# A two-layer decoder trunk on one core: results of the last expert weighed on ScalarE, a rewritten tail, squares ahead of weight splits, sizes rounded to 64 bytes

## The chip, the cores and the metric

The kernel runs on one core of a Trainium2 chip. The metric is the time of one execution in microseconds (us), here the median of three runs. Engines: PE (TensorE, matmuls), DVE (VectorE), ACT (ScalarE), POOL (GpSimd), SP (SyncE, which issues most DMAs).

## The reference

Input x is 256 tokens of 1024 numbers, in float32. Two layers follow, each of a token mixer (attention of two kinds over one projection) and a feed-forward part; layer 0 has a dense one (width 2816), layer 1 has eight experts, of which each token uses two:

```python
def moe_ffn(h, w_router, w1, w3, w2):
    logits = (h @ w_router).astype(jnp.float32)
    top_v, top_i = lax.top_k(logits, TOP_K)
    top_w = jax.nn.softmax(top_v, axis=-1)
    gates = jnp.sum(jax.nn.one_hot(top_i, N_EXPERTS, dtype=jnp.float32) * top_w[..., None], axis=-2)
    y = jnp.zeros_like(h)
    for e in range(N_EXPERTS):
        y = y + gates[..., e:e + 1].astype(h.dtype) * swiglu(h, w1[e], w3[e], w2[e])
    return y
...
        h = rms_norm(x, g_ffn[l]) * (1.0 + sc_f) + sh_f
...
        x = x + (1.0 + gt_f) * y
    return rms_norm(x, g_final)
```

## The kernel before

Tokens lie in two tiles of 128 partitions. Weights stream from memory in units of 128 x 2048 numbers (1 MB) into a ring of 11 buffers (`raw`). Each float32 unit is split for PE into two parts: ACT writes the rounded part `w_hi` (three buffers, line 473) and DVE the rest `w_lo` in place of `raw` (line 479), each in two halves of 1024 columns. PE then makes three matmuls for every product (lines 1450 to 1452): high x high, high x low, low x high. SP issues the load of a unit when PE has finished the unit 11 before it; ACT splits a unit when PE has finished the unit 3 before it. Every engine runs its own list of instructions in the order in which the program has them, and semaphores join the lists.

A norm whose result is not needed at once ("late": before the dense part, before layer 1, before the experts) goes as follows. ACT squares x by quarters with a running sum (`quarter_squares`, line 645), DVE adds the sums into `ms` (`late_mean`, line 1024), POOL raises `ms` to the power -1/2 (line 613), PE spreads `rstd` into a row (line 1517) behind transposes of x (line 1502), and ACT and DVE scale and split the transposed x (`evac_h`, `late_norm`).

The expert stage takes passes over eight experts (`one_pass` on every engine), each of 128 token slots. A pass has 33 units in 11 blocks; a block j has an A and a B unit (the two halves of the up projection) and the C unit of block j-1 (down). In each block PE transposes the activations of the block before (line 1698), ACT copies them rounded (`expert_aT`, line 821), DVE writes the rest (line 1268), and PE uses both in the down matmuls. DVE's list in a block is: expert_aT, two halves of w_lo, act_f (line 1262), four halves of w_lo.

The results of a pass are written by POOL to memory, `y_scr`, at two places for each token: its first and its second choice. In the last pass SP loads them back as four tiles `results` ahead of units 12, 14, 16 and 18, and DVE adds one of them into x at the end of each of blocks 6 to 9 (`take_results`, lines 1377 and 1378): results x weight x gate_f, then x + that.

The last pass's own results stay in two PSUM banks and go through the tail: ACT rounds them (`y_hi`, line 901), DVE writes the rest (`y_lo`, line 1421), PE spreads them from slots to tokens in four pieces (lines 1803, 1804), DVE weighs each piece (line 1429) and adds it to x (line 1434), ACT squares x (line 906). Then come `ms`, POOL's power, and the scaling of the output: DVE tile 0 (line 1442), ACT tile 1 (line 911) over a product that DVE made beforehand (line 1439). SP stores the two tiles (line 572).

Of the kernel before, what the change touches and what calls it, by code (L numbers as in the profile page):

```python
# [29 lines left out]
P = 128  # L30
# [118 lines left out]
def build(nc, x_in, pos_in, pos_cols, consts_in, cols_in, b_ada, diff_lambda, g_final, w_static, w_moe, out):  # L149
# [20 lines left out]
    with ExitStack() as ctx:  # L170
# [6 lines left out]
        def size(shape, dt=F32):  # L177
            n = 2 if dt == BF16 else 4
            for s in shape[1:]:
                n *= s  # L180
            return (n + 31) // 32 * 32
# [187 lines left out]
        y_hi_ready, y_lo_ready, scattered, tail_scaled = (sem(n) for n in ("y_hi_ready", "y_lo_ready", "scattered", "tail_scaled"))  # L369
        y_ready, y_zeroed, y_written, home_sum, home_ready, results_in, g_scaled, out_act = (sem(n) for n in ("y_ready", "y_zeroed", "y_written", "home_sum", "home_ready", "results_in", "g_scaled", "out_act"))  # L370
# [130 lines left out]
        def _(sp):  # L501
# [39 lines left out]
            def expert_units(p, expert, last=False):  # L541
                for r in range(UPP):
                    if last and r in (12, 14, 16, 18):
                        if r == 12:
                            sp.wait_ge(xn_stored, 16)
                            sp.wait_ge(y_written, p * 16 + 16)
                        a = (r - 12) // 2
                        sp.dma_start(results[:, a, :], y_scr[a * P:(a + 1) * P, :]).then_inc(results_in, 16)
# [21 lines left out]
            for t in range(TILES):  # L570
                sp.wait_ge(final_ready if t == 0 else out_act, 1)
                sp.dma_start(out[0, t * P:(t + 1) * P, :], xn[:, t, :]).then_inc(stored, 16)
            sp.wait_ge(stored, 16 * TILES)
# [3 lines left out]
        def _(pool):  # L577
# [3 lines left out]
            for (kind, l), r in rms.items():  # L581
                if kind == "final":
# [24 lines left out]
                    pool.wait_ge(moe_in_x, 3)  # L607
                    nc.gpsimd.tensor_tensor(ms[:, rms[("final", 1)], 4:6], neg_half[:, 0:2], neg_half[:, 0:2], ALU.mult)
# [16 lines left out]
        def _(act):  # L625
# [113 lines left out]
            def layer_attention(l):  # L739
# [8 lines left out]
                else:  # L748
                    act_hi(act, split_unit(h0 + 2))
                    quarter_squares(("h", 1), [(FFN_ADDED - 3 + 2 * t + half, t, half) for t in range(TILES) for half in range(2)])  # L750
# [45 lines left out]
                for i in range(3 if l == 0 else 0):  # L796
# [4 lines left out]
                quarter_squares(("f", l), [(WO_ADDED[l][half] - 1 + t, t, half) for half in range(2) for t in range(TILES)])  # L801
                evac_h("f", l)
# [63 lines left out]
            def one_pass(p, last):  # L866
# [7 lines left out]
                for j in range(BLOCKS):  # L874
# [13 lines left out]
                    if not last and j == 8:  # L888
                        evac_gathered(p + 1)
                if not last:  # L890
# [8 lines left out]
            act.wait_ge(unit_done, Unit(ffn_index[("C", BLOCKS - 1)], n_last).done)  # L899
            for b in range(2):  # L900
                nc.scalar.activation(y_hi[:, b * NB:(b + 1) * NB], bank[b], ACT.Copy).then_inc(y_hi_ready, 1)
# [9 lines left out]
            nc.scalar.activation(xn[:, 1, :], xn[:, 1, :], ACT.Copy, scale=rstd[:, rms[("final", 1)], 1:2]).then_inc(out_act, 1)  # L911
# [3 lines left out]
        def _(dve):  # L915
# [235 lines left out]
            def layer_attention(l):  # L1151
                h0 = split_of[("in", l, 0, 0)]
                if l == 1:
                    late_mean("h", 1)
                    dve_lo(dve, split_unit(h0 + 2))
# [8 lines left out]
                if l == 1:  # L1164
                    late_norm("h", 1)
                for i in range(4 if l == 0 else 0):
# [61 lines left out]
                if l == 0:  # L1228
                    dve_lo(dve, split_unit(H_WO[l] + 6))
# [5 lines left out]
                late_norm("f", l)  # L1235
                if l == 1:
# [136 lines left out]
            def take_results(a):  # L1373

                k, t = a // TILES, a % TILES
                dve.wait_ge(results_in, 16 * (a + 1))
                link(nc.vector.scalar_tensor_tensor(results[:, a, :], results[:, a, :], top_w[:, t, 2 + k:3 + k], gate_f[:], ALU.mult, ALU.mult))
                mark(nc.vector.tensor_tensor(x[:, t, :], x[:, t, :], results[:, a, :], ALU.add))

            def one_pass(p, last):  # L1380
# [3 lines left out]
                for j in range(BLOCKS):  # L1384
# [21 lines left out]
                    if last and 6 <= j < 10:  # L1406
                        take_results(j - 6)
# [9 lines left out]
            one_pass(n_last, True)  # L1417
            for b in range(2):
                dve.wait_ge(y_hi_ready, b + 1)
                cs = slice(b * NB, (b + 1) * NB)  # L1420
                nc.vector.tensor_tensor(y_lo[:, cs], bank[b], y_hi[:, cs].bitcast(F32), ALU.subtract).then_inc(y_lo_ready, 1)
            dve.wait_ge(dve_step, steps_done[0])
            for i in range(5):
                if i < 4:
                    t, cs = i // 2, slice((i % 2) * NB, (i % 2 + 1) * NB)
                    dve.wait_ge(scattered, i + 1)
                    if i >= 2:
                        dve.wait_ge(moe_in_x, i - 1)
                    nc.vector.scalar_tensor_tensor(tmp[:, i % 2, :], bank[5 + i % 3], gate_t[:, t, bass.ds(n_pass, 1)], gate_f[:, cs],
                                                   ALU.mult, ALU.mult).then_inc(tail_scaled, 1)  # L1430
                if i:
                    t, cs = (i - 1) // 2, slice(((i - 1) % 2) * NB, ((i - 1) % 2 + 1) * NB)
                    dve.wait_ge(tail_scaled, i)
                    nc.vector.tensor_tensor(x[:, t, cs], x[:, t, cs], tmp[:, (i - 1) % 2, :], ALU.add).then_inc(moe_in_x, 1)

            dve.wait_ge(gate_a_row, 48)
            dve.wait_ge(moe_in_x, 4)
            late_mean("final", 1)
            nc.vector.tensor_tensor(xn[:, 1, :], x[:, 1, :], gate_a[:], ALU.mult).then_inc(g_scaled, 1)
# [512 lines left out]
```

## Time and profile before

| | before |
|---|---|
| median of three runs | 1412.59 us (1412.36 to 1412.98) |
| the profiled execution: its time, its span | 1414.55 us, 1412.7 us |
| PE busy | 1324.0 us (94%) |
| PE weight loads busy | 1037.9 us (73%) |
| DVE busy | 1042.9 us (74%) |
| ACT busy | 879.2 us (62%) |
| POOL busy | 33.1 us |
| moved by DMA | 413.80 MB, mean 293 GB/s |
| chain that ended last | PE 83%, DVE 8%, issue 4%, ACT 2%, DMA 2% |

The span runs from the first to the last instruction; the execution's own time has some 2 us around it. A busy share is an average over stages with different limits, so the stages are read one by one, in the rows below. In a timeline each row has its start, its duration, the engine, the line, what it writes and reads, and in brackets the idle time of the engine before it, with what ended it. Rows with a count (x2) stand for instructions that follow one another.

### The profile page before, as it was taken

Reading aid. Unit: us, or ns where it says so; the run is one execution under the profiler, and the core shown is the slowest. Engines: PE = TensorE matmul, PEld = TensorE weight load, DVE = VectorE, ACT = ScalarE, POOL = GpSimd, SP = SyncE. Lnnn points to the kernel's source line nnn. Section 1 sums busy time; section 2 is a strip of 40 time slices with the busy share of each in tenths; the row PEclk is TensorE's granted clock in tenths of the full one; section 3 lists DMA queues with packets and bytes.
Section 4 is the critical chain, followed back from the end, with each engine's and each line's share of the span. In section 5 each row is a group of like instructions: output and inputs, shape, how many; then the busy total and the mean of one; then the engine's idle time right before and its main releaser. Section 6 shows DMA issues by size and latency. Waiting matters only on the chain.

```text
span 1412.7 us, 19574 instructions
## 1 busy us (share of the span) xinstructions
PE 1324.0 (94%) x6317; PEld 1037.9 (73%) x6317; DVE 1042.9 (74%) x1439; ACT 879.2 (62%) x1347; POOL 33.1 (2%) x53
## 2 busy tenths in 40 slices
PE   4999889999989998689999999999999999999994
PEld 1876667677768867568877787788788777877873
DVE  5644654444455456679899899888998998998896
ACT  2645543334335455457877777878778778778773
POOL 0000000000000000000000000000000000000000
PEclk9999989999998996779999999999999999999998
DMA  9966834867644560349999999999999999999960
GB/s 367 388 234 272 299 132 175 325 241 273 251 136 157 203 269 4 145 168 363 369 371 362 361 380 362 371 371 369 370 364 369 371 363 356 386 366 354 421 245 30
DMA packets 66003, 413.80 MB, mean 293 GB/s; under 512 B 6944, under 2 KB 13344, under 8 KB 18976
## 3 DMA queue, kind: packets, MB, share of 16 engines
q1 hardware_dynamic: 63520, 404.22, 74.9%
q0 software_dynamic: 2160, 7.87, 1.5%
q10 hardware_dynamic: 272, 1.05, 0.2%
q8 instruction: 30, 0.49, 0.1%
q14 instruction: 21, 0.17, 0.0%
HBM read 403.93 MB, written 9.18 MB: 292 GB/s over the span
## 4 chain that ended last, share of the span: by engine, by line
PE 83%; DVE 8%; issue 4%; ACT 2%; DMA 2%; SPq 0%; DVEq 0%; POOL 0%; POOLq 0%; ACTq 0%
PE bank L1450 24%; PE bank L1452 24%; PE bank L1451 24%; DVE w_lo L479 3%; PE bank L1468 2%; DMA raw<-in_w_static 2%; PE bank L1564 2%; PE bank L1698 2%; PE bank L1502 1%; PE bank L1593 1%; ACT w_hi L473 1%; PE bank L1577 1%; PE bank L1848 0%; PE bank L1494 0%; DVE act_f L1262 0%
## 5 line engine op out<-in xcount | busy, mean ns | idle before, releaser
L479 DVE TENSOR_TENSOR w_lo<-raw,w_hi 128x1024 fp32r<-128x1024 f32 (+2 forms) x662 | 764.7, 1206 | 140.3 <-ACT w_hi L473 140.0
L473 ACT ACTIVATE w_hi<-raw 128x1024 fp32r<-128x1024 f32 (+2 forms) x662 | 650.1, 1042 | 72.7 <-PE bank L1452 71.8
L1450 PE MATMUL bank<-w_hi,xg_hi 128*128 128x512 f32 x704 | 288.1, 409 | 4.1 <-DVE xg_lo L1366 4.1
L1452 PE MATMUL bank<-w_hi,xg_lo 128*128 128x512 f32 x704 | 279.6, 397 | 0.0
L1451 PE MATMUL bank<-w_lo,xg_hi 128*128 128x512 f32 x704 | 279.2, 397 | 0.0
L1450 PE MATMUL bank<-w_hi,TH 128*128 128x512 f32 (+2 forms) x400 | 158.2, 395 | 2.9 <-ACT TH L683 1.8
L1452 PEld LDWEIGHTS bank<-w_hi,xg_lo 128*128 128x128 f32 x704 | 132.9, 189 | 31.9
L1450 PEld LDWEIGHTS bank<-w_hi,xg_hi 128*128 128x128 f32 x704 | 133.0, 189 | 31.6 <-issue 4.2
L1451 PE MATMUL bank<-w_lo,TH 128*128 128x512 f32 (+2 forms) x400 | 154.7, 387 | 0.0
L1452 PE MATMUL bank<-w_hi,TL 128*128 128x512 f32 (+2 forms) x400 | 154.7, 387 | 0.0
L1451 PEld LDWEIGHTS bank<-w_lo,xg_hi 128*128 128x128 f32 x704 | 133.3, 189 | 27.6
L1450 PE MATMUL bank<-w_hi,expert_aT 128*128 128x512 f32 x352 | 140.9, 400 | 6.6 <-DVE expert_aT L1268 6.6
L1452 PE MATMUL bank<-w_hi,expert_aT 128*128 128x512 f32 x352 | 139.2, 396 | 0.0
L1451 PE MATMUL bank<-w_lo,expert_aT 128*128 128x512 f32 x352 | 139.1, 395 | 0.0
L821 ACT ACTIVATE expert_aT<-bank 128x256 fp32r<-128x256 f32 x88 | 34.2, 388 | 113.9 <-PE bank L1698 113.9
L815 ACT ACTIVATE silu<-bank 128x256 f32<-128x256 f32 x110 | 41.2, 385 | 90.9 <-PE bank L1452 90.9
L1450 PEld LDWEIGHTS bank<-w_hi,TH 128*128 128x128 f32 x400 | 78.0, 195 | 26.6 <-issue 12.8
L1452 PEld LDWEIGHTS bank<-w_hi,TL 128*128 128x128 f32 x400 | 77.6, 194 | 14.0
L1451 PEld LDWEIGHTS bank<-w_lo,TH 128*128 128x128 f32 x400 | 78.1, 195 | 12.7
L1450 PEld LDWEIGHTS bank<-w_hi,expert_aT 128*128 128x128 f32 x352 | 66.1, 188 | 26.5 <-issue 11.4
L1452 PEld LDWEIGHTS bank<-w_hi,expert_aT 128*128 128x128 f32 x352 | 66.1, 188 | 16.0
L1451 PEld LDWEIGHTS bank<-w_lo,expert_aT 128*128 128x128 f32 x352 | 66.2, 188 | 15.1
(290 smaller groups left out, 1193.8 us busy)
## 6 DMA issues: line engine op xcount, KB each, us to landing
raw<-in_w_moe SPq DMA_DIRECT2D x264, 1024.0 KB, 4.9
raw<-in_w_static SPq DMA_DIRECT2D x103, 1024.0 KB, 6.2
raw<-in_w_static SPq DMA_DIRECT2D x8, 576.0 KB, 6.7
raw<-in_w_static SPq DMA_DIRECT2D x4, 768.0 KB, 15.6
y_scr<-consts SPq DMA_DIRECT2D x4, 512.0 KB, 9.2
results<-y_scr SPq DMA_DIRECT2D x4, 512.0 KB, 8.9
x<-in_x SPq DMA_DIRECT2D x1, 1024.0 KB, 7.8
gate_a<-in_b_ada SPq DMA_DIRECT2D x2, 512.0 KB, 8.9
```

The source lines that it names most:

```text
L473: nc.scalar.activation(w_hi[:, u.hi_slot, hs], raw[:, u.slot, cs], ACT.Copy).then_inc(hi_ready, 1)
L479: nc.vector.tensor_tensor(w_lo[:, u.slot, cs], raw[:, u.slot, cs], w_hi[:, u.hi_slot, hs].bitcast(F32), ALU.subtract).then_inc(lo_ready, 1)
L815: nc.scalar.activation(silu[:, t, :], b[:, 0:FB], ACT.Silu).then_inc(silu_done, 1)
L821: nc.scalar.activation(aT[tiles][0][:, j % 2, 0:w], b[:, 0:w], ACT.Copy).then_inc(aT_hi_ready, 1)
L1450: nc.tensor.matmul(dst, hi, wh, start=first, stop=False)
L1451: nc.tensor.matmul(dst, hi, wl, start=False, stop=False)
L1452: return nc.tensor.matmul(dst, lo, wh, start=False, stop=last)
L1468: ins = nc.tensor.matmul(ADA[32 * g:32 * g + 32, :], cond_rep[:, k, :], raw[:, u.slot, g * NB:(g + 1) * NB], start=(k == 0), stop=(k == AD ...
L1502: ins = nc.tensor.transpose(bank[4 + f % 3][0:rows, i * P:(i + 1) * P], src, ident)
L1564: ins = nc.tensor.matmul(dst, q_[:, hh * SEQ + t * P:hh * SEQ + (t + 1) * P], k_[:, hh * SEQ:hh * SEQ + n], start=True, stop=True)
L1577: ins = nc.tensor.transpose(bank[3 + s % 2][:, i * P:(i + 1) * P], probs[:, s % 3, hh, k * P:(k + 1) * P], ident)
L1698: ins = nc.tensor.transpose(b[:, i * P:(i + 1) * P], act_f[:, t, c * P:(c + 1) * P], ident)
```

## The change

Sizes of tiles in SBUF are rounded up to 64 instead of 32 bytes, so that most tiles behind `cols` move. In the last pass SP loads the four results ahead of units 12, 13, 14 and 15, in the order second choice, first choice of tile 0, then of tile 1; ACT multiplies the second-choice tiles by their weight at the end of blocks 4 and 5, and DVE needs three operations a tile, one at the end of each of blocks 4 to 9. In the tail DVE first multiplies the two banks by gate_f (into a buffer that is free by then), ACT and DVE split that product, and DVE adds each spread piece to x in one operation. A small multiplication on POOL ahead of its last power is gone. The last product with g_final covers half a tile and stands ahead of `ms`; the output leaves in three stores. Before layer 1, ACT's squares stand ahead of a unit's split; before the dense part, ahead of one of three; DVE's part of those splits goes behind the norm.

```diff
-            return (n + 31) // 32 * 32
+            return (n + 63) // 64 * 64
...
@@ SP, the last pass
-                    if last and r in (12, 14, 16, 18):
+                    if last and r in (12, 13, 14, 15):
...
-                        a = (r - 12) // 2
+                        a = (TILES, 0, TILES + 1, 1)[r - 12]
                         sp.dma_start(results[:, a, :], y_scr[a * P:(a + 1) * P, :]).then_inc(results_in, 16)
@@ SP, the stores
-            for t in range(TILES):
-                sp.wait_ge(final_ready if t == 0 else out_act, 1)
-                sp.dma_start(out[0, t * P:(t + 1) * P, :], xn[:, t, :]).then_inc(stored, 16)
-            sp.wait_ge(stored, 16 * TILES)
+            for ready, n, t, cs in ((out_act, 1, 1, slice(0, NB)), (final_ready, 1, 0, slice(0, D)), (final_ready, 2, 1, slice(NB, D))):
+                sp.wait_ge(ready, n)
+                sp.dma_start(out[0, t * P:(t + 1) * P, cs], xn[:, t, cs]).then_inc(stored, 16)
+            sp.wait_ge(stored, 16 * 3)
@@ POOL, ahead of the last power
-                    pool.wait_ge(moe_in_x, 3)
-                    nc.gpsimd.tensor_tensor(ms[:, rms[("final", 1)], 4:6], neg_half[:, 0:2], neg_half[:, 0:2], ALU.mult)
@@ ACT, before layer 1 and before the dense part
+                    quarter_squares(("h", 1), [(FFN_ADDED - 3 + 2 * t + half, t, half) for t in range(TILES) for half in range(2)])
                     act_hi(act, split_unit(h0 + 2))
-                    quarter_squares(("h", 1), [(FFN_ADDED - 3 + 2 * t + half, t, half) for t in range(TILES) for half in range(2)])
...
-                for i in range(3 if l == 0 else 0):
+                for i in range(2 if l == 0 else 0):
                     act_hi(act, split_unit(H_WO[l] + 4 + i))
...
                 quarter_squares(("f", l), [(WO_ADDED[l][half] - 1 + t, t, half) for half in range(2) for t in range(TILES)])
+                if l == 0:
+                    act_hi(act, split_unit(H_WO[l] + 6))
                 evac_h("f", l)
@@ ACT, the last pass and the tail
+                    if last and j in (4, 5):
+                        t = j - 4
+                        act.wait_ge(results_in, 16 * (2 * t + 1))
+                        nc.scalar.activation(results[:, TILES + t, :], results[:, TILES + t, :], ACT.Copy, scale=top_w[:, t, 3:4]).then_inc(weighed, 1)
...
-            act.wait_ge(unit_done, Unit(ffn_index[("C", BLOCKS - 1)], n_last).done)
             for b in range(2):
-                nc.scalar.activation(y_hi[:, b * NB:(b + 1) * NB], bank[b], ACT.Copy).then_inc(y_hi_ready, 1)
+                act.wait_ge(y_gated, b + 1)
+                nc.scalar.activation(y_hi[:, b * NB:(b + 1) * NB], xg32[:, 4 * b:4 * b + 4, :].rearrange("p c s -> p (c s)"), ACT.Copy).then_inc(y_hi_ready, 1)
...
-            nc.scalar.activation(xn[:, 1, :], xn[:, 1, :], ACT.Copy, scale=rstd[:, rms[("final", 1)], 1:2]).then_inc(out_act, 1)
+            nc.scalar.activation(xn[:, 1, 0:NB], xn[:, 1, 0:NB], ACT.Copy, scale=rstd[:, rms[("final", 1)], 1:2]).then_inc(out_act, 1)
@@ DVE, the two norms
                     late_mean("h", 1)
-                    dve_lo(dve, split_unit(h0 + 2))
...
                     late_norm("h", 1)
+                    dve_lo(dve, split_unit(h0 + 2))
...
                 late_mean("f", l)
-                if l == 0:
-                    dve_lo(dve, split_unit(H_WO[l] + 6))
...
                 late_norm("f", l)
+                if l == 0:
+                    dve_lo(dve, split_unit(H_WO[l] + 6))
@@ DVE, the results
-            def take_results(a):
-
-                k, t = a // TILES, a % TILES
-                dve.wait_ge(results_in, 16 * (a + 1))
-                link(nc.vector.scalar_tensor_tensor(results[:, a, :], results[:, a, :], top_w[:, t, 2 + k:3 + k], gate_f[:], ALU.mult, ALU.mult))
-                mark(nc.vector.tensor_tensor(x[:, t, :], x[:, t, :], results[:, a, :], ALU.add))
+            def take_results(i):
+
+                t = i // 3
+                own = results[:, t, :]
+                if i % 3 == 0:
+                    dve.wait_ge(results_in, 16 * (2 * t + 2))
+                    dve.wait_ge(weighed, t + 1)
+                    mark(nc.vector.scalar_tensor_tensor(own, own, top_w[:, t, 2:3], results[:, TILES + t, :], ALU.mult, ALU.add))
+                elif i % 3 == 1:
+                    dve.wait_ge(dve_step, steps_done[0])
+                    mark(nc.vector.tensor_tensor(own, own, gate_f[:], ALU.mult))
+                else:
+                    dve.wait_ge(dve_step, steps_done[0])
+                    mark(nc.vector.tensor_tensor(x[:, t, :], x[:, t, :], own, ALU.add))
...
-                    if last and 6 <= j < 10:
-                        take_results(j - 6)
+                    if last and 4 <= j < 10:
+                        take_results(j - 4)
@@ DVE, the tail
+            gated = [xg32[:, 4 * b:4 * b + 4, :].rearrange("p c s -> p (c s)") for b in range(2)]
+            dve.wait_ge(unit_done, Unit(ffn_index[("C", BLOCKS - 1)], n_last).done)
+            for b in range(2):
+                nc.vector.tensor_tensor(gated[b], bank[b], gate_f[:, b * NB:(b + 1) * NB], ALU.mult).then_inc(y_gated, 1)
...
-                nc.vector.tensor_tensor(y_lo[:, cs], bank[b], y_hi[:, cs].bitcast(F32), ALU.subtract).then_inc(y_lo_ready, 1)
+                nc.vector.tensor_tensor(y_lo[:, cs], gated[b], y_hi[:, cs].bitcast(F32), ALU.subtract).then_inc(y_lo_ready, 1)
...
-            for i in range(5):
-                if i < 4:
-                    t, cs = i // 2, slice((i % 2) * NB, (i % 2 + 1) * NB)
-                    dve.wait_ge(scattered, i + 1)
-                    if i >= 2:
-                        dve.wait_ge(moe_in_x, i - 1)
-                    nc.vector.scalar_tensor_tensor(tmp[:, i % 2, :], bank[5 + i % 3], gate_t[:, t, bass.ds(n_pass, 1)], gate_f[:, cs],
-                                                   ALU.mult, ALU.mult).then_inc(tail_scaled, 1)
-                if i:
-                    t, cs = (i - 1) // 2, slice(((i - 1) % 2) * NB, ((i - 1) % 2 + 1) * NB)
-                    dve.wait_ge(tail_scaled, i)
-                    nc.vector.tensor_tensor(x[:, t, cs], x[:, t, cs], tmp[:, (i - 1) % 2, :], ALU.add).then_inc(moe_in_x, 1)
+            for i in range(4):
+                t, cs = i // 2, slice((i % 2) * NB, (i % 2 + 1) * NB)
+                dve.wait_ge(scattered, i + 1)
+                nc.vector.scalar_tensor_tensor(x[:, t, cs], bank[5 + i % 3], gate_t[:, t, bass.ds(n_pass, 1)], x[:, t, cs],
+                                               ALU.mult, ALU.add).then_inc(moe_in_x, 1)
...
+            nc.vector.tensor_tensor(xn[:, 1, 0:NB], x[:, 1, 0:NB], gate_a[:, 0:NB], ALU.mult).then_inc(g_scaled, 1)
             late_mean("final", 1)
-            nc.vector.tensor_tensor(xn[:, 1, :], x[:, 1, :], gate_a[:], ALU.mult).then_inc(g_scaled, 1)
...
             nc.vector.scalar_tensor_tensor(xn[:, 0, :], x[:, 0, :], rstd[:, r, 0:1], gate_a[:], ALU.mult, ALU.mult).then_inc(final_ready, 1)
+            nc.vector.scalar_tensor_tensor(xn[:, 1, NB:], x[:, 1, NB:], rstd[:, r, 1:2], gate_a[:, NB:], ALU.mult, ALU.mult).then_inc(final_ready, 1)
```

PE's list is the same, but for one wait: before it reuses the first bank of the spread pieces it waits for the first sum in x instead of the first weighed piece.

## Rows read from the trace of the kernel before

**Rows 1.** Timeline of PE in the last pass: the transposes of a block, and waits.

```profile
1346.31 0.38 PE L1698 MATMUL bank<-consts,act_f 128*128 128x128 f32 x2
1354.91 0.38 PE L1698 MATMUL bank<-consts,act_f 128*128 128x128 f32 x2
...
1374.14 0.38 PE L1698 MATMUL bank<-consts,act_f 128*128 128x128 f32 x2
1378.38 0.49 PE L1450 MATMUL bank<-w_hi,expert_aT 128*128 128x512 f32 x1 [1.05 <-DVE expert_aT L1268]
1384.07 0.38 PE L1698 MATMUL bank<-consts,act_f 128*128 128x128 f32 x2
1390.83 0.44 PE L1698 MATMUL bank<-consts,act_f 128*128 128x128 f32 x2 [0.87 <-DVE act_f L1262]
```

**Rows 2.** Timeline of ACT (block 5) and DVE (blocks 6 to 8), last pass.

```profile
1338.10 0.39 ACT L821 ACTIVATE expert_aT<-bank 128x256 fp32r<-128x256 f32 x1 [1.48 <-PE bank L1698]
...
1347.14 0.42 DVE L1268 TENSOR_TENSOR expert_aT<-bank,expert_aT 128x256 fp32r<-128x256 f32 x1 [0.16 <-ACT expert_aT L821]
...
1375.37 1.28 DVE L1377 SCALAR_TENSOR_TENSOR results<-results,top_w,gate_f 128x1024 f32<-128x1024 f32 x1
1376.69 1.23 DVE L1378 TENSOR_TENSOR x<-x,results 128x1024 f32<-128x1024 f32 x1
1377.83 0.42 DVE L1268 TENSOR_TENSOR expert_aT<-bank,expert_aT 128x256 fp32r<-128x256 f32 x1
1378.16 2.35 DVE L479 TENSOR_TENSOR w_lo<-raw,w_hi 128x1024 fp32r<-128x1024 f32 x2
```

**Rows 3.** Timeline of the tail, behind the last matmul of the last pass.

```profile
1395.50 1.08 ACT L901 ACTIVATE y_hi<-bank 128x512 fp32r<-128x512 f32 x2 [3.80 <-PE bank L1452]
1396.13 1.29 DVE L1421 TENSOR_TENSOR y_lo<-bank,y_hi 128x512 fp32r<-128x512 f32 x2 [3.98 <-ACT y_hi L901]
...
1397.88 1.41 DVE L1429 SCALAR_TENSOR_TENSOR tmp<-bank,gate_t,gate_f 128x512 f32<-128x512 f32 x2 [0.47 <-PE bank L1804]
...
1403.58 0.61 ACT L906 ACTIVATE results<-x 128x512 f32<-128x512 f32 x1
...
1404.42 0.16 DVE L1024 SCALAR_TENSOR_TENSOR ms<-ssq 128x2 f32<-128x2 f32 x1 [0.90 <-ACT results L906]
1404.50 1.22 DVE L1439 TENSOR_TENSOR xn<-x,gate_a 128x1024 f32<-128x1024 f32 x1
1404.66 1.65 POOL L613 TENSOR_TENSOR rstd<-ms,neg_half 128x2 f32<-128x2 f32 x1 [1.09 <-DVE ms L1024]
1406.34 1.28 DVE L1442 SCALAR_TENSOR_TENSOR xn<-x,rstd,gate_a 128x1024 f32<-128x1024 f32 x1 [0.62 <-POOL rstd L613]
1406.40 1.15 ACT L911 ACTIVATE xn<-xn,rstd 128x1024 f32<-128x1024 f32 x1 [2.12 <-POOL rstd L613]
1407.65 0.82 SPq L572 DMA_DIRECT2D out<-xn  x2
```

**Rows 4.** Instructions that write `out`: the time from issue to landing.

```profile
DMA to landing us min/median/max: 2.7/3.4/4.2
```

**Rows 5.** Timeline of the three late norms: PE before the dense part, POOL later.

```profile
192.90 2.60 PE L1502 MATMUL bank<-consts,x 128*128 128x128 f32 x12 [1.99 <-DVE x L1253]
...
196.40 1.23 PE L1517 MATMUL bank<-consts,rstd 128*128 128x128 f32 x4 [0.90 <-POOL rstd L613]
...
422.18 1.14 POOL L613 TENSOR_TENSOR rstd<-ms,neg_half 128x2 f32<-128x2 f32 x1 [225.84 <-DVE ms L1024]
...
582.53 0.70 POOL L613 TENSOR_TENSOR rstd<-ms,neg_half 128x2 f32<-128x2 f32 x1 [30.54 <-DVE ms L1024]
```

**Rows 6.** Busy time by stretch: length, each engine, PE's granted clock, DMA.

```profile
193.00:193.50 0.50, 0.50 (x4) 0.50 (x5) 0.00 (x0) 0.50 (x3) 0.00 (x0) 0.70 0.00 0
```

**Rows 7.** Costliest groups of instructions: count, busy us, mean ns, idle before.

```profile
L1450 PEld LDWEIGHTS bank<-w_hi,xg_hi 128*128 128x128 f32 x704 | 133.0, 189 | 31.6 <-issue 4.2
...
L1450 PEld LDWEIGHTS bank<-w_hi,TH 128*128 128x128 f32 x400 | 78.0, 195 | 26.6 <-issue 12.8
```

More of the change, by code:

```diff
@@ L368, in build @@
         gathered, xg_evac, xg_split = sem("gathered"), sem("xg_evac"), sem("xg_split")
-        y_hi_ready, y_lo_ready, scattered, tail_scaled = (sem(n) for n in ("y_hi_ready", "y_lo_ready", "scattered", "tail_scaled"))
-        y_ready, y_zeroed, y_written, home_sum, home_ready, results_in, g_scaled, out_act = (sem(n) for n in ("y_ready", "y_zeroed", "y_written", "home_sum", "home_ready", "results_in", "g_scaled", "out_act"))
+        y_hi_ready, y_lo_ready, scattered, y_gated = (sem(n) for n in ("y_hi_ready", "y_lo_ready", "scattered", "y_gated"))
+        y_ready, y_zeroed, y_written, home_sum, home_ready, results_in, weighed, g_scaled, out_act = (sem(n) for n in ("y_ready", "y_zeroed", "y_written", "home_sum", "home_ready", "results_in", "weighed", "g_scaled", "out_act"))
         silu_warm, logits_copied = sem("silu_warm"), sem("logits_copied")
@@ L1801, in scatter @@
                     if i == 3:
-                        pe.wait_ge(tail_scaled, 1)
+                        pe.wait_ge(moe_in_x, 1)
                     nc.tensor.matmul(dst, token_of[:, t * P:(t + 1) * P], y_hi[:, cs], start=True, stop=False)
```

## The prediction

> **What bounds the kernel now.** I began with the page's busy shares and slices: TensorE (PE) is busy 94% of the span, and DMA is near full only in the expert stage. So a gain exists only where PE waits, or after its last matmul. Next I took the waits of PE alone, window by window, then the timelines of the few places that they name. The reader is to see three.
>
> First, the last expert pass. A free block of it takes PE 1354.91 − 1346.31 = 8.60 us [rows 1]. The blocks in which VectorE (DVE) adds results into x take 1384.07 − 1374.14 = 9.93 us, and PE stands 1.05 us for expert_aT. There DVE is the bound: it has no idle time, and the two result operations take 1377.83 − 1375.37 = 2.46 us of its block [rows 2].
>
> Second, the tail: after the last matmul everything is one chain of DVE, ScalarE (ACT), PE, GpSimd (POOL) and the output DMA, from 1395.50 to the end of the span, 1412.7 [rows 3].
>
> Third, the gap before the dense stage: PE stands 0.90 us for rstd [rows 5].
>
> Elsewhere the change touches nothing that PE waits for, and what other engines gain there is worth nothing.
>
> **The last expert.** Without results a DVE block costs 9.93 − 2.46 = 7.47 us. Before, four blocks carry two operations of 1024 columns; now six blocks (4 to 9) carry one. Back to back such an operation costs 1.20 (a scalar_tensor_tensor; its duration 1.28 less the overlap of 0.08) or 1.14 (a tensor_tensor, 1377.83 − 1376.69). The new block is 8.61 to 8.67 us against PE's 8.60: DVE just fits. What decides is the phase. Let T be the start of a block's transposes on PE. In a free block expert_aT starts at T+0.83 (1347.14 − 1346.31 [rows 1, 2]). Where PE stalled it started at T+3.69, and PE stood 1.05 plus 0.18 of restart, so the limit is about T+2.46. One result operation moves it to about T+1.8: 0.16 of idle goes first, the rest is lag. The lag does not grow, since DVE otherwise waits for ACT several times in a block, 1.13 us in all (8.60 − 7.47). So the stalls of blocks 6 to 9 go.
>
> The end: the transposes of block 10 stood at 1384.07; they come at 1354.91 + 3 × 8.60 = 1380.71. From there expert_aT at +1.80, 0.33 to the next instruction (1378.16 − 1377.83), a pair of w_lo halves 2.27 (2.35 less the overlap), act_f 0.42 and 0.05 to PE: the last transposes at 1385.58 instead of 1390.83 [rows 1, 2]. Term: **−5.2 us**. Bounds: −5.7 (PE never waits: T+4.41, from the transposes, 0.2, and 12 + 6 matmuls of (8.60 − 0.2)/36 = 0.233) and −4.4 (DVE's lag passes its limit once, 0.8).
>
> ACT takes two operations over. The nearest row, an activation of 1024 columns with a scale per partition, takes 1.15 us; ACT's idle time at that point is 1.48 us, in block 4, behind token_of [rows 2, 3]. It is hidden, ends some 0.4 us before DVE asks, and without that cover costs at most 1.15, once. On SyncE the four loads move from every second to every unit of 12 to 15. Behind each stand the weight loads; a load is issued when the unit 11 before it is done and split when the unit 3 before it is, 8 units or some 23 us (8.60/3 each) later. I cost them at nothing.
>
> **The tail.** Let E be the end of the last matmul, 1395.47, just ahead of y_hi [rows 3].
> - DVE now first multiplies the bank by gate_f, so y_lo starts at E+1.37 instead of E+0.66: +0.71.
> - Then four operations (bank × gate_t + x) at 0.70 each instead of eight. The last begins ACT's last square at E+6.0 instead of E+8.11 (1403.58 − 1395.47).
> - PE now stands 2.2 us before the scatter. Before the dense stage it stood 2.0 us, resumed at 192.90, and the granted clock fell to its lower level inside the window of 193.0 to 193.5 [rows 5, 6]. I take the fall as the case here: 0.3 us more (a pair of matmuls becomes 0.86 instead of 0.46, half hidden under DVE), E+6.3. If the clock holds, this is 0.
> - ms follows 0.84 us after that square starts, the power on POOL 0.24 after ms [rows 3]. The power took 1.65 us here, with DVE's multiply into xn of 1.22 beside it; 1.14 ahead of layer 1, where w_lo of 576 columns stand beside it; and 0.70 ahead of the router, where DVE has only small work [rows 3, 5]. Now DVE's half multiply runs ahead of ms under the square (some 0.65, as y_lo of the same width, within 0.84), and DVE is still during the power: I take 0.70, bounds 0.70 and 1.65. rstd at E+8.1 instead of E+10.84.
> - DVE finishes tile 0 after 1.28 and the other half tile 0.75 later; ACT's half needs some 0.72. Three stores are issued, at about E+8.9, E+9.4 and E+10.1. Before, two stores were issued at E+12.18 and 0.4 later, and landed after 2.7 and 4.2 us [rows 3, 4]. The second came 1.9 us after the first, so 512 KB take at most 1.9. The new 1 MB starts 3.3 us earlier than the old and ends at E+13.5 by that rate. If part of the 1.9 is the second issue (0.4), it ends at E+12.9. I take E+13.2, plus the 0.45 that follow the landing now.
>
> So the tail is 13.65 instead of 17.23 us: **−3.6 us**, bounds −2.3 (the power still 1.65, store rate 1.9) and −4.4 (clock holds, stores at the faster rate).
>
> Three stores instead of two meet a rule of the Trainium skill ("SBUF — State Buffer", section "The DMA setup-cost knee"): each DMA pays some 2 us whatever its size, so one large transfer beats several. By its formula, as an estimate, the last 256 KB land 2.6 us after their issue, E+12.8, which is 0.4 better than the term above and not a loss: the fixed parts of the three overlap.
>
> **The two norms.** Dense stage: the squares start before the last w_hi instead of behind it, and w_lo follows the norm. The last square then waits for x alone and starts some 0.85 us earlier, and the power loses its neighbour w_lo (0.9): rstd would come at about 194.6 instead of just before 196.40. But PE is in its transposes (192.90, 2.60 us) until 195.5, so only PE's idle 0.90 is won [rows 5]: **−0.9 us**. The moved pair of w_hi lies in ACT's wait for the matmul of rstd; the moved pair of w_lo comes behind the norm, while PE still has two units of 24 matmuls ahead of that one. Without this cover a pair costs up to 2.35 [rows 2]. Bounds −0.9 and 0. The second norm of this kind: its last squares wait for x, not for w_hi; only the power shortens (1.14 to 0.70), and PE's transposes end when rstd arrives. I take **0**, bounds −0.4 and 0.
>
> **Sizes.** 64 instead of 32 bytes moves most tiles behind cols from 32 past a 64-byte line onto one. In the trace, weight loads of xg (off the line) take 189 ns, of TH (on it) 195 ns; both lie under a matmul's spacing of 233 ns [rows 7]. **0**.
>
> **Sum.** −5.2 − 3.6 − 0.9 + 0 + 0 = −9.7 us. The profiled execution took 1414.55 (span 1412.7); the median of the runs is 1412.59, 2.0 less. Its own time would be 1404.9; from the median the forecast is 1402.9.
>
> **Rivals.**
> - *DVE stays the bound of the last pass.* For: 8.67 against 8.60. Against: 1.13 us of waits per free block absorb the operation. If every one of six blocks loses 0.4, it is 2.4 back: 1405.3. Chance 0.10.
> - *The tail gives back.* The power keeps 1.65 us and the stores don't speed up: 1.3 back, 1404.2; with a late clock 1405. Chance 0.11.
> - *POOL's power runs cold*, since the small multiplication ahead of it goes. Against: 0.70 after 30.5 us of idle; 1.14 after 225.8, with DVE beside it [rows 5]. From these rows the worst is 1.65 again, and another such span if code must come first: 1405.5. Chance 0.03. The Trainium skill ("GPSIMD Engine Reference", section "2.1 Instruction dispatch") has the first call of a freshly loaded kernel pay some 6 us; by that, as an estimate, 1408.9. Rows 5 show no such price after long idle.
> - *Slower: alignment hits PE's weight loads.* Some 3,168 loads of xg and expert_aT stand beside matmuls spaced by 233 ns. From 236 ns on, 3 ns × 3,168 = 9.5 us eat the whole gain; at 240 ns it is 21 us, 1424. Against: TH, on the line, takes 195. Chance 0.03.
> - *It doesn't do what it says*: DVE's results and the tail come out as before, only the norm gains: 1411.7. Chance 0.02.
>
> **How the numbers follow.** The forecast (1401.0 to 1404.2) has 0.71. The range reaches over half of the first two rivals: 1400.6 to 1405.4. Faster by over 0.2% (2.8 us, about what can be told from no change) is forecast plus the first three rivals, 0.95; within it 0.02; slower 0.03.
>
> **What would show it.** Right: the last transposes of the last pass near 1384.7 in the new trace (0.9 from the norm); no wait for expert_aT over 0.3 in it; the last two powers near 0.70; stores landing some 13.2 us behind the last matmul. Wrong: blocks of the last pass over 8.8 us, a last power above 1.2, weight loads of xg above 200 ns.

## The result and the profile after

The changed kernel takes 1390.7 us (median of 4 runs, 1386.67 to 1391.86), the kernel before 1412.47 on the same chip: a ratio of 0.9849, 95% interval 0.9825 to 0.9872. The forecast was 1402.9, range 1400.6 to 1405.4. The direction was right and the size was not: 21.8 us were won where 9.7 were forecast, and the time lies below the range. The profiled execution took 1391.16 us (span 1389.3, 23.4 less than before).

The table divides both spans at fixed marks: the transposes of x ahead of the dense part, the cast into xg_hi that begins each expert pass, the last expert matmul, the end of the span.

| stretch of the profiled span | before | after | difference | forecast |
|---|---|---|---|---|
| start to the transposes of x | 192.90 | 192.48 | −0.4 | 0 |
| from there to the first product with TH | 9.65 | 8.55 | −1.1 | −0.9 |
| from there to the first xg_hi | 409.29 | 407.14 | −2.2 | 0 |
| seven expert passes | 677.50 | 667.50 | −10.0 | 0 |
| last pass, to its last matmul | 106.12 | 100.07 | −6.05 | −5.2 |
| tail | 17.24 | 13.56 | −3.7 | −3.6 |

The line that the forecast had at nothing is the seven passes, 1.43 us each. Here are one pass of before and one of after, by stretch: length, busy time of PE, of its weight loads, of DVE, ACT and POOL, then PE's granted clock, the share of DMA and its rate.

```profile
902.00:998.81 96.81, 96.37 (x432) 76.95 (x431) 87.51 (x99) 74.67 (x99) 2.36 (x4) 1.00 0.96 369
```

```profile
894.03:989.43 95.40, 94.95 (x432) 76.98 (x431) 87.39 (x98) 74.62 (x99) 2.35 (x4) 1.00 0.97 374
```

PE is busy but for 0.45 us in both, at the full clock in both, with as many instructions. Weight loads, DVE and ACT take the same time. So no wait went: the matmuls themselves stand closer together. A product here is one such matmul of 128x128 by 512 numbers; its moving operand is w_hi or w_lo, its stationary one, which its weight load reads, is the tile named last in a row (TH, xg_lo, expert_aT). The timeline of PE shows their spacing. First before, two products with TH that lie 24 products apart, and two with xg_lo that lie 9 apart:

```profile
184.63 0.39 PE L1450 MATMUL bank<-w_hi,TH 128*128 128x512 f32 x1
...
190.07 0.39 PE L1450 MATMUL bank<-w_hi,TH 128*128 128x512 f32 x1
...
1285.62 0.40 PE L1452 MATMUL bank<-w_hi,xg_lo 128*128 128x512 f32 x1
...
1287.72 0.40 PE L1452 MATMUL bank<-w_hi,xg_lo 128*128 128x512 f32 x1
```

That is 5.44 / 24 = 226.7 ns a product with TH and 2.10 / 9 = 233.3 ns with xg. After, nine with xg again:

```profile
1271.96 0.39 PE L1462 MATMUL bank<-w_hi,xg_lo 128*128 128x512 f32 x1
...
1274.02 0.39 PE L1462 MATMUL bank<-w_hi,xg_lo 128*128 128x512 f32 x1
```

2.06 / 9 = 228.9 ns. A pass has 396 such products; 1.43 us over 396 are 3.6 ns each. The weight-load row that the prediction looked at did not move at all (189 ns a load in both [rows 7]):

```profile
L1460 PEld LDWEIGHTS bank<-w_hi,xg_hi 128*128 128x128 f32 x704 | 133.1, 189 | 29.2 <-issue 4.5
```

The places that the prediction did work out look as it said in the main. In the last pass these are PE's transposes of four blocks, its last product [rows 1], and DVE's expert_aT of two blocks:

```profile
1331.72 0.38 PE L1708 MATMUL bank<-consts,act_f 128*128 128x128 f32 x2
1340.19 0.38 PE L1708 MATMUL bank<-consts,act_f 128*128 128x128 f32 x2
...
1365.62 0.38 PE L1708 MATMUL bank<-consts,act_f 128*128 128x128 f32 x2
1371.14 0.44 PE L1708 MATMUL bank<-consts,act_f 128*128 128x128 f32 x2 [0.88 <-DVE act_f L1266]
...
1375.34 0.40 PE L1462 MATMUL bank<-w_hi,expert_aT 128*128 128x512 f32 x1
```

```profile
1333.56 0.42 DVE L1272 TENSOR_TENSOR expert_aT<-bank,expert_aT 128x256 fp32r<-128x256 f32 x1
...
1368.06 0.42 DVE L1272 TENSOR_TENSOR expert_aT<-bank,expert_aT 128x256 fp32r<-128x256 f32 x1
```

Blocks take PE 8.47 us (1340.19 − 1331.72; four of them to 1365.62 are 33.90), and the waits for expert_aT in the blocks with results are gone; one of 0.44 at the start of the pass stands in both traces. The last transposes still wait 0.88 for act_f, as they did before (0.87). They come at 1371.14, not near the 1384.7 that the prediction gave as its mark, since the stages ahead of them are shorter. The tail [rows 3]:

```profile
1375.77 1.29 DVE L1433 TENSOR_TENSOR xg<-bank,gate_f 128x512 f32<-128x512 f32 x2 [3.31 <-PE bank L1462]
1377.16 1.29 DVE L1437 TENSOR_TENSOR y_lo<-xg,y_hi 128x512 fp32r<-128x512 f32 x2
1378.00 0.48 PE L1813 MATMUL bank<-y_hi,token_of 128*128 128x512 f32 x1 [2.26 <-DVE y_lo L1437]
1378.92 2.73 DVE L1442 SCALAR_TENSOR_TENSOR x<-bank,gate_t,x 128x512 f32<-128x512 f32 x4 [0.47 <-PE bank L1814]
1381.68 0.63 ACT L910 ACTIVATE results<-x 128x512 f32<-128x512 f32 x1
1382.68 0.72 POOL L611 TENSOR_TENSOR rstd<-ms,neg_half 128x2 f32<-128x2 f32 x1 [98.48 <-DVE ms L1028]
1383.44 1.28 DVE L1451 SCALAR_TENSOR_TENSOR xn<-x,rstd,gate_a 128x1024 f32<-128x1024 f32 x1 [0.84 <-POOL rstd L611]
1384.25 1.54 SPq L572 DMA_DIRECT2D out<-xn  x3
```

With E = 1375.74, y_lo starts at E+1.42 (said: 1.37), the last square at E+5.94 (6.0 if the clock holds), the power takes 0.72 (0.70), and the span ends at E+13.56 (13.65). The norm before the dense part, with the last two late powers [rows 5]:

```profile
192.48 2.82 PE L1512 MATMUL bank<-consts,x 128*128 128x128 f32 x12 [1.98 <-DVE x L1257]
195.09 1.00 PE L1527 MATMUL bank<-consts,rstd 128*128 128x128 f32 x4
```

```profile
418.45 0.70 POOL L611 TENSOR_TENSOR rstd<-ms,neg_half 128x2 f32<-128x2 f32 x1 [224.29 <-DVE ms L1028]
...
578.63 0.70 POOL L611 TENSOR_TENSOR rstd<-ms,neg_half 128x2 f32<-128x2 f32 x1 [30.30 <-DVE ms L1028]
```

The idle time of 0.90 ahead of rstd is gone.

### The profile page after: what moved, and what is told of

Its sections match the earlier page's. It is cut to its first block, busy times and chain, and to the rows that moved or that the text cites. A ratio compares the mean times of both kernels' runs of the same rounds, so it can differ in the third digit from the quotient of the medians.

```text
span 1389.3 us, 19573 instructions
## 1 busy us (share of the span) xinstructions
PE 1308.4 (94%) x6317; PEld 1037.9 (75%) x6317; DVE 1037.3 (75%) x1436; ACT 879.6 (63%) x1349; POOL 30.1 (2%) x52
## 4 chain that ended last, share of the span: by engine, by line
PE 79%; issue 10%; DVE 6%; ACT 2%; DMA 2%; SPq 0%; DVEq 0%; POOL 0%; ACTq 0%; POOLq 0%
PE bank L1460 23%; PE bank L1462 23%; PE bank L1461 23%; PE bank L1478 3%; PE bank L1512 2%; DVE w_lo L479 2%; PE bank L1574 2%; DMA raw<-in_w_static 2%; PE bank L1708 1%; PE bank L1603 1%; PE bank L1587 1%; ACT w_hi L473 1%; PE bank L1858 0%; PE bank L1504 0%; DVE tmp L1253 0%
## 5 line engine op out<-in xcount | busy, mean ns | idle before, releaser
L1461 PEld LDWEIGHTS bank<-w_lo,TH 128*128 128x128 f32 x400 | 77.5, 194 | 12.5
L1462 PEld LDWEIGHTS bank<-w_hi,expert_aT 128*128 128x128 f32 x352 | 66.2, 188 | 14.2
L1461 PEld LDWEIGHTS bank<-w_lo,expert_aT 128*128 128x128 f32 x352 | 66.2, 188 | 14.2
```

What stands on the lines that cost most here:

```text
L1461: nc.tensor.matmul(dst, hi, wl, start=False, stop=False)
L1462: return nc.tensor.matmul(dst, lo, wh, start=False, stop=last)
```

## The experiments

**The sizes apart from the rest.** The first question was whether the rounding alone made the 12 us beyond the forecast, or something else. One kernel has the rounding and nothing else, one everything but the rounding.

```diff
-            return (n + 31) // 32 * 32
+            return (n + 63) // 64 * 64
```

> The kernel before, its sizes alone rounded to 64 bytes. In the trace after, an expert pass takes 95.41 us where it took 96.83, 396 products of it each 3.6 ns closer to the next; 8 passes and the dense stage give 12.5 us that the prediction did not have. Theory A (the rounding does it): passes of 95.4 us, about 1412.5 - 12.5 = 1400. Theory B (one of the other edits or a better clock in the measured runs does it): passes stay at 96.8 us and the time at 1412, as the prediction priced the sizes.

> The kernel after with the old rounding to 32 bytes. Theory A (the rounding is the whole of what the prediction lacked): 1390.7 + 12.5 = 1403.2, which is the prediction without its error, and passes of 96.8 us. Theory B (something else): under 1395.

Measured: 1400.37 us (1398.92 to 1400.56), ratio 0.9908 [0.9888, 0.9928], passes of 95.42 us; and 1401.63 us (1399.16 to 1404.54), ratio 0.9922 [0.9896, 0.9947], passes of 96.85. Theory A holds. The rounding is worth 12.5 us on the kernel before, and the rest of the change 11.2 on the kernel before and 9.7 on the rounded one.

**Which tiles.** TensorE's stationary operands were the first suspect, its moving operand w_hi the second. The edits, cut to their core: the first two pairs of added lines belong to the stationary tiles (dense_aT, not shown, was moved by 32 bytes likewise), the last pair to w_hi.

```diff
+        top[0] += 32
         xg_hi = sb("xg_hi", [P, KC, SLOTS], F32R)
         xg_lo = sb("xg_lo", [P, KC, SLOTS], F32R)
+        top[0] += 32
...
+        top[0] += 32
         expert_aT = [sb(f"expert_aT{i}", [P, 2, FB], F32R) for i in range(2)]
+        top[0] += 32
...
+        top[0] += 32
         w_hi = sb("w_hi", [P, HIS, UNIT], F32R)
+        top[0] += 32
```

> The kernel before, with only dense_aT, xg_hi, xg_lo and the two expert_aT moved to starts at multiples of 64 bytes (32 bytes further), every other tile where it was. Theory A1 (TensorE's stationary operand, which these tiles are, costs each product 3.6 ns when it starts 32 bytes off): all of the gain, about 1400, passes of 95.4. Theory A2 (it is the other tiles, read and written by ScalarE, VectorE and DMA off the boundary): no change, 1412, passes of 96.8.

> The kernel after with w_hi, and w_hi alone, started 32 bytes off the 64-byte boundary: it is the moving operand of two of three products, written by ScalarE and read by VectorE. Theory A1 in its narrow form (only the stationary operand matters): 1391, passes of 95.4. In its wide form (any operand of TensorE off the boundary costs 3.6 ns a product): about two thirds of the passes' gain is lost again, 264 of 396 products x 3.6 ns = 0.95 us a pass, with the dense and attention stages some 10 to 12 us in all: about 1402.

Measured: 1409.44 us (ratio 0.9979 [0.9965, 0.9993]) with passes of 96.70, and 1402.51 us (0.9928 [0.9909, 0.9947]) with passes of 96.3. A1 fell: the stationary tiles lay on 64-byte lines as after and still cost nearly the old time. A2 did not follow either, since moving w_hi took 0.9 us a pass, as if each operand counted. Both edits did more than their texts say. In the first, tiles behind the moved ones shifted too, by 64 or 128 bytes, and expert_aT by 96 in all. In the second, everything behind w_hi moved by 64 bytes, so the stationary tiles stood elsewhere too. What both left over was the relation of the two operands.

**The addresses alone.** A kernel of nothing but matmuls, 64 to each pair of start addresses, one source line for each pair:

```python
return [(bank[g % 8], stationary[:, i % chunks * P:i % chunks * P + P], moving[:, i // 4 % 4 * NB:i // 4 % 4 * NB + NB], i == 0, i == 63) for i in range(64)]
...
for o, s, m, a, z in run(2, 8, piece("fixed", 131072, 8 * P), piece("moving", 65536, UNIT)): mm(o, s, m, start=a, stop=z)
```

> Nothing of the model: x is copied to the output, and TensorE alone works, 64 products of 128x128 by 512 (fp32r, as in the expert passes) for each of 98 pairs of start addresses, with nothing else on the chip's other engines. 64 pairs are a grid of stationary and moving starts at 0 to 224 bytes within 256, 20 set one of them further off, 12 take the real addresses of w_hi and of TH, dense_aT, xg_hi and expert_aT in the kernels before, after and of the earlier experiments. Moving the stationary tiles alone to a 64-byte boundary gave 0.14 us of the 1.42 us a pass, and moving w_hi alone off it cost 0.9. Theory P (a property of the start of each operand by itself): rows or columns of the grid differ, 230 against 233.6 ns a product, and the real addresses of after stand with the fast ones. Theory D (the two operands' addresses relative to each other, as they are read at the same time): the grid changes along its diagonals. Theory O (not the PE's operands at all, but something else in the layout): all pairs alike within 0.5 ns.

It ran once, at the full clock (1.00). In the timeline of PE the rows follow one another without a gap, so the distance of two starts, over 64, is the time of a product. L187 to L194 have the moving tile at 0 and the stationary one at 0, 32, 64, ... 224 bytes. The others have w_hi's real address: L271 with that of TH, L272 with dense_aT before; L275, L276 and L277 with xg_hi before, in the kernel with the stationary tiles alone, and after; L278 with xg_hi another 64 bytes on; L281 with expert_aT after.

```profile
54.61 14.68 PE L187 MATMUL bank<-moving,fixed 128*128 128x512 f32 x64
69.12 15.09 PE L188 MATMUL bank<-moving,fixed 128*128 128x512 f32 x64
84.05 15.10 PE L189 MATMUL bank<-moving,fixed 128*128 128x512 f32 x64
98.98 15.15 PE L190 MATMUL bank<-moving,fixed 128*128 128x512 f32 x64
113.96 15.04 PE L191 MATMUL bank<-moving,fixed 128*128 128x512 f32 x64
128.84 15.09 PE L192 MATMUL bank<-moving,fixed 128*128 128x512 f32 x64
143.77 14.83 PE L193 MATMUL bank<-moving,fixed 128*128 128x512 f32 x64
158.44 15.09 PE L194 MATMUL bank<-moving,fixed 128*128 128x512 f32 x64
...
1297.81 14.68 PE L271 MATMUL bank<-w,t 128*128 128x512 f32 x64
1312.33 15.09 PE L272 MATMUL bank<-w,d 128*128 128x512 f32 x64
...
1356.86 15.09 PE L275 MATMUL bank<-w,g 128*128 128x512 f32 x64
1371.78 15.10 PE L276 MATMUL bank<-w,g 128*128 128x512 f32 x64
1386.71 14.82 PE L277 MATMUL bank<-w,g 128*128 128x512 f32 x64
1401.37 14.68 PE L278 MATMUL bank<-w,g 128*128 128x512 f32 x64
1415.89 15.09 PE L279 MATMUL bank<-w,g 128*128 128x512 f32 x64
...
1445.69 15.09 PE L281 MATMUL bank<-w,g 128*128 128x512 f32 x64
1460.62 14.69 PE L282 MATMUL bank<-w,g 128*128 128x512 f32 x64
```

L187 takes (69.12 − 54.61) / 64 = 226.7 ns, L188 233.3, L193 (158.44 − 143.77) / 64 = 229.2. The grid of 64 pairs has the same eight numbers on its diagonals, whichever operand is moved (ns a product, mean of the eight pairs with that distance; the pairs of one distance lie within 0.7 ns):

| stationary − moving, mod 256 | 0 | 32 | 64 | 96 | 128 | 160 | 192 | 224 |
|---|---|---|---|---|---|---|---|---|
| ns | 226.8 | 233.2 | 233.3 | 234.1 | 232.4 | 233.3 | 229.2 | 233.3 |

Farther distances (256 to 16,384 bytes) repeat these by their rest modulo 256. So it is theory D: in the grid each start by itself means nothing, and a 64-byte line means nothing either. One of the 98 pairs does not fit: L281, at distance 192, took (1460.62 − 1445.69) / 64 = 233.3 ns and not 229.2, while products with expert_aT at that same distance stand 228.9 ns apart on average in the passes of the changed kernel. So the distance is not the whole of it, and what set this pair apart stays open.

The distance also explains the two experiments ahead of the sweep. Relative to w_hi, xg_hi stood at 32 before (L275, 233.1 ns), at 64 in the first (L276, 233.3), at 192 after (L277, 229.1). In the second, products with w_hi stood at 224 and those with w_lo at 0: (2 × 233.3 + 226.7) / 3 = 231.1 ns, where its trace shows 231.6 with xg and 232.1 with expert_aT on average in the passes.

**Back in the kernel.** If distance decides, three kernels follow: after at distance 0, before at distance 0 with its sizes untouched, and after at distance 128, on 64-byte lines but slow. The edit (the third kernel has + 128 for + 0):

```diff
+        w_hi_at = raw_at + size([P, RAW, UNIT])
+        top[0] += (w_hi_at + 0 - top[0]) % 256
         region = top[0]
```

> The kernel after, its tiles behind the small ones (all of TensorE's stationary tiles but TH and TL are among them) moved together by 64 bytes, so that their starts equal w_hi's and w_lo's to multiples of 256 bytes. Theory D (it is the distance between the stationary and the moving tile, taken modulo 256, that sets the spacing: 226.7 ns at 0, 229.2 at 192, where the rounding happened to put it, 232.4 to 234 elsewhere): 2.5 ns less for each of 396 products a pass, passes of 94.4 us, 8.6 us with the dense stage: 1382; 1386 if the weights' DMA, whose engines are busy 0.99 of the time, then ends the passes. Theory S (starts at multiples of 64 bytes): 1391.

> The kernel before, its sizes rounded to 32 bytes as they were, the same tiles moved together to distance 0 (mod 256) from w_hi. Theory D: 233.3 to 226.7 ns a product, 2.6 us a pass, 20.9 in 8 passes, 1.7 in the dense stage: 1412.5 - 22.6 = 1390, some 1.3 more if the last pass stays bound by VectorE. Theory S: no better than the rounding alone, 1400.

> The kernel after, the same tiles moved to distance 128 (mod 256): every start still a multiple of 64 bytes, nothing else changed. Theory D: 232.4 ns in place of 229.2, 1.27 us a pass, 10.1 in 8 passes and 0.8 in the dense stage: 1390.7 + 10.9 = 1401.6. Theory S: 1391.

Measured: 1384.44 us (1384.01 to 1389.11; ratio 0.9820 [0.9792, 0.9847]), 1393.21 (0.9873 [0.9842, 0.9905]) and 1398.88 (0.9914 [0.9885, 0.9943]). A pass of the first and one of the third, by stretch as above:

```profile
889.71:984.56 94.85, 94.39 (x432) 76.89 (x431) 87.22 (x98) 74.64 (x99) 2.35 (x4) 1.00 0.96 376
```

```profile
895.91:992.51 96.60, 96.16 (x432) 77.12 (x431) 87.46 (x98) 74.62 (x99) 2.35 (x4) 1.00 0.96 369
```

Passes take 94.84, 94.83 and 96.60 us. Theory D holds in all three, theory S in none, though each gained or lost 2 to 3 us less than D's sum said: the third has every tile on a 64-byte line and lost 8 of the rounding's 12.5 us. The first is the fastest kernel of this study. Its interval against before overlaps that of the change as a whole, so the time alone does not prove the step from 1390.7 to 1384.4; the passes, 95.40 to 94.84, do. They fell short of the 94.4 expected, and the timeline of PE shows where:

```profile
939.78 0.39 PE L1464 MATMUL bank<-w_hi,xg_lo 128*128 128x512 f32 x1
...
945.22 0.39 PE L1464 MATMUL bank<-w_hi,xg_lo 128*128 128x512 f32 x1
945.45 0.38 PE L1710 MATMUL bank<-consts,act_f 128*128 128x128 f32 x2
...
945.90 0.39 PE L1463 MATMUL bank<-w_lo,xg_hi 128*128 128x512 f32 x1
...
947.97 0.39 PE L1463 MATMUL bank<-w_lo,xg_hi 128*128 128x512 f32 x1
```

The 24 products ahead of the transposes at 945.45 take 5.44 / 24 = 226.7 ns each, as in the sweep; the nine behind them take 2.07 / 9 = 230.0. Over five passes the products 2 to 13 behind a break in the series (transposes or another small matmul) stand 229.2 ns apart and all later ones 226.7. With 14 breaks a pass that is some 0.4 us, about what was missing. Why a series starts slower stays open.

**The forecast's own terms.** The tail, the last pass and the norms, each alone on the kernel before. The cores of the three edits:

```diff
-                nc.scalar.activation(y_hi[:, b * NB:(b + 1) * NB], bank[b], ACT.Copy).then_inc(y_hi_ready, 1)
+                act.wait_ge(y_gated, b + 1)
+                nc.scalar.activation(y_hi[:, b * NB:(b + 1) * NB], xg32[:, 4 * b:4 * b + 4, :].rearrange("p c s -> p (c s)"), ACT.Copy).then_inc(y_hi_ready, 1)
...
-                    if last and 6 <= j < 10:
-                        take_results(j - 6)
+                    if last and 4 <= j < 10:
+                        take_results(j - 4)
...
-                for i in range(3 if l == 0 else 0):
+                for i in range(2 if l == 0 else 0):
```

> The kernel before with the tail of the change alone (gate into the result banks, one operation for each scattered quarter, three stores, no warm power on GpSimd). The prediction's term: 3.6 us less behind the last matmul of the last pass (17.2 to 13.6), so 1409; its rival that the cold power or the wait for the gate gives it back: 1411 or more.

> The kernel before with the change's last pass alone (two of four result rows weighed on ScalarE, six VectorE operations over six blocks, the four result loads one step apart). The prediction's term: 5.2 us, from the split of the gathered rows to the last expert matmul 106.1 - 5.2 = 100.9, and 1412.2 - 5.2 = 1407. Rival (VectorE stays the bound at 9 us or more a block): 2 to 3 us at most, 1409.5.

> The kernel before with the two moves of a split behind a norm alone. The prediction's term: 0.9 us at the norm before the dense layer (TensorE's idle time of 0.90 ahead of the product with rstd there goes) and nothing at the norm before layer 1, 1411.3. Rival (the moved split is late for its own products): the same idle time stands at the products with w_hi and w_lo a few us later, and 1412.2. The time can hardly tell these apart; the trace at the two places does.

Measured: 1409.44 us (0.9984 [0.9968, 0.9999]), 1406.56 (0.9962 [0.9949, 0.9975]) and 1410.06 (0.9986 [0.9974, 0.9998]): 2.8, 6.2 and 2.7 us. The times alone are coarse for terms of this size; the traces are finer. The last pass alone runs from the cast to its last matmul in 100.91 us:

```profile
1285.36 0.68 DVE L1369 CAST xg_hi<-xg 128x1024 fp32r<-128x1024 f32 x1
```

```profile
1385.87 0.40 PE L1465 MATMUL bank<-w_hi,expert_aT 128*128 128x512 f32 x1
```

106.12 − 100.91 = 5.2, the term to the tenth. The tail alone took 14.20 us, 3.0 less; there the granted clock fell to 0.50, and PE's matmuls of the scatter (the spread from slots to tokens) stretched from 0.40 to 0.63 us:

```profile
1393.90 0.40 PE L1448 MATMUL bank<-w_hi,expert_aT 128*128 128x512 f32 x1
...
1398.51 0.63 PE L1800 MATMUL bank<-y_lo,token_of 128*128 128x512 f32 x1
```

In four kernels with the new tail, the change itself among them, the scatter kept the clock, and the tail took 13.5 to 13.8; in the other two, this one and the one at distance 128, it took 14.1 to 14.2. The norms alone go from the transposes of x to the first product with TH in 8.55 us and lose the idle time ahead of rstd:

```profile
189.97 2.82 PE L1504 MATMUL bank<-consts,x 128*128 128x128 f32 x12 [1.99 <-DVE x L1255]
192.59 1.00 PE L1519 MATMUL bank<-consts,rstd 128*128 128x128 f32 x4
...
198.52 0.76 PE L1452 MATMUL bank<-w_hi,TH 128*128 128x512 f32 x1 [2.22 <-ACT TH L683]
```

In the six profiles without the moves this stretch is 9.14 (five times) or 9.65, in the six with them 8.55 (three times) or 7.38. Without the moves the 9.14 stands whether the clock falls in the transposes of x (granted clock 0.50) or holds (1.00), since PE then waits for rstd. With them it is 8.55 where the clock fell and 7.38 where it held. So the moves give 0.6 or 1.8 us.

## Why the prediction was right and wrong

**Sizes: the step that failed.** The term was 0 and measured 12.5 us. Two things went wrong in it. It read the duration of a weight load (189 ns), which is the same before and after, and compared it with "a matmul's spacing of 233 ns" as with a fixed property of the engine. But the 233 were themselves the cost: TH's products, in the same trace and of the same shape, stand 226.7 ns apart, and those rows were there to be read. And it had no bound on the side of a gain: the rival on alignment let the rounding only hurt. With the 3,168 products of the passes, 3.6 ns in either direction is 11.4 us, more than any other term of the sum. The 264 products with dense_aT, whose distance changed likewise, add the rest of the 12.5: they stand 229.1 ns apart on average in place of 233.1, 1.1 us in all. Even so, the sign could not have been read from the trace of before: it had only distances 32 and 0, not the 192 to which the rounding moved the tiles, and 192 is the one value beside 0 that is much better than 32. That the rounding landed on it was luck: it could as well have been 128, as in the kernel that lost 8 us again.

The Trainium skill ("SBUF — State Buffer", section "Who interferes with whom") counts TensorE's two reads, of the moving operand and of the weights, as independent, with TensorE waiting on nobody. The sweep, where no other engine works, shows up to 7 ns a product that depend on the two addresses together (226.8 at distance 0, 234.1 at 96), and here the measurement decides. That the two reads meet in the memory is argued from this and not shown.

**The last pass** (−5.2): 5.2 in the kernel with it alone and in the one without the rounding (100.93). In the full change it is 6.05, the closer products included. The step "The lag does not grow" holds only where PE's block is 8.6 us: in the kernel with this part alone expert_aT starts 1.6 to 1.8 us behind the transposes throughout. In the full change DVE has blocks of 8.61 to 8.67 us without idle time against PE's 8.47, and the lag grows by 0.1 to 0.2 a block, from 1.84 (1333.56 − 1331.72) to 2.44 (1368.06 − 1365.62), just short of the limit of 2.46. That rival stayed out because only six blocks carry results; in the still faster kernel at distance 0 the lag reached 2.48, and PE's last such block took 8.62 instead of 8.41.

**The tail** (−3.6): −3.7 in the profiled execution, −3.0 to −3.7 over the profiles. Two of its steps missed and nearly cancelled, so the close sum is partly luck. I took PE's clock to fall before the scatter (0.3 us); here it held. The first store was issued at E+8.51 (said: 8.9), yet the end came only 0.1 earlier than said, so the stores took 0.3 more. The three landed 2.8, 3.4 and 3.5 us after their issue; for the last, the formula of the Trainium skill ("SBUF — State Buffer", section "The DMA setup-cost knee") gave an estimate of 2.6. The bound of −4.4 does not come out of what is named with it: 3.6 and two parts of 0.3 make 4.2.

**The power of POOL** took 0.72 us after POOL had been idle for 98 us: the rival of a cold power fell, and nothing like the 6 us of its estimate shows.

**The norms** (−0.9 and 0): −1.1 and about 0. The −1.1 is against the one profile of 9.65; against the 9.14 of the others it is the 0.6 or 1.8 above, as the clock goes. Before layer 1 the power shortened from 1.14 to 0.70, and the distance of the transposes of x to the first product with TH is 6.82 before and 6.88 after.

**What the comparison of two profiles adds by chance.** Of the 2.2 us between the first product with TH and the first xg_hi, 1.6 lie in the last 24 products of the dense stage: before, seven of them took 0.63 us and an eighth 0.57, at a granted clock of 0.50, behind a wait of 1.47 us; after, the wait is the same and none of them did. That drop stands in 6 of the 12 profiles of this study, with and without each part of the change, so it belongs to none. The closer products with dense_aT are worth some 1.0 of the 2.2 outside these 24, and about 0.5 was lost elsewhere in the stretch.

Without the sizes the sum stands within the scatter of the runs: 9.7 forecast; 9.7 between the rounded kernel and the change, 11.2 between before and the change without rounding, and 11.7 for the three parts alone. That the first of these agrees to the tenth is luck, as runs of one kernel lie up to 7 us apart.

## What to carry to other kernels

Where an engine is busy for 94% of the span, the first number to question is the spacing of its instructions: compare it between tiles of the same shape, and treat any difference as a term that can have either sign, times the count. A change that "only moves addresses" also changes the distance between operands, so for products like these price it by distances and not by lines. To place TensorE's stationary tiles at w_hi's address modulo 256 costs at most 255 bytes and was worth 19 us on the kernel before.

## What the hardware showed that I had not expected

At the full clock, a 128x128 by 512 product in fp32r (the kernel's matmul type), issued back to back with its weight load, takes 226.8 ns where both operands' starts agree modulo 256 bytes, 229.2 where the stationary one lies 192 further, and 232.4 to 234.1 in the other six steps of 32 bytes; one pair of 98 broke this (233.3 at 192). In the kernel at distance 0 about the first ten products behind a break do not reach the 226.7 (nine of them took 230.0 on average). The recorded duration of the weight load doesn't show any of it (189 ns at distances 32 and 192).
